# Two-block mixer and expert network on one core: root and reciprocal of the norm sums taken on 2 or 8 columns, with tokens on partitions, and spread again by TensorE

## The edit

Norms 1, 5, 6 and 7 and both head norms form their sums with tokens on partitions: the squares are the weights, and a few columns of ones move through them. For the four norms this gives two useful columns (two groups of 128 tokens), for the head norm eight (two groups of tokens, four heads). ScalarE and VectorE take root and reciprocal of these columns alone, and TensorE then spreads them over all partitions into bank 4 by matmuls with the broadcast column as weights and the identity moving (`spread_rstd`, and eight such matmuls for a head norm). The apply step reads the spread values from PSUM. Norms 0, 2, 3 and 4 stay.

The number and place of the `keep_busy` matmuls change: 14 become 4 before and 4 after the spread in norms 1 and 5, 10 become 4 and 4 in norm 6, and 8 become 4 in the output projection. In the head norm's stage the order changes as well. ScalarE copies the attention output from PSUM to `mix` (a new instruction), takes the root before, not after, it makes the high halves 2 and 3 of its order, and applies Silu before them too. VectorE takes the reciprocal before the low halves 2 and 3. TensorE forms the head sums ahead of the modulation step (`ADA2_TAIL`, empty in layer 0, one step in layer 1).

```diff
@@ -604,6 +604,8 @@
         SQ_AT = {0: 0, 1: 4, 3: 12, 4: 24, 5: 32, 6: 40, 7: 48}
         SQ_D_AT = {0: 0, 1: 4, 3: 10, 4: 16, 5: 22, 6: 28, 7: 34}
         SS_BANK = {0: 4, 1: 0, 3: 4, 4: 4, 5: 0, 6: 4, 7: 0}
+        COMPACT, O_RSTD = {1: 1, 5: 3, 6: 5, 7: 6}, (2, 4)
+        rstd_ps = PB[4][:, T:N2]
         SS_AT = {0: 0, 1: 1, 3: 4, 4: 5, 5: 7, 6: 8, 7: 9}
 
 
@@ -933,6 +935,14 @@
                     order = range(KT)
                 else:
                     order = [0, 1, 2, 3, 7, 4] if k == 3 else [0, 7]
+                if k in COMPACT:
+                    pe.wait_ge(S("sq_d"), SQ_D_AT[k] + 6)
+                    pe.wait_ge(S("sq_a"), SQ_AT[k] + KT)
+                    for tt in range(2):
+                        for x, t in enumerate(order):
+                            m = mm(PB[SS_BANK[k]][:, 2 * tt:2 * tt + 2], sq[:, t, tt * P:(tt + 1) * P], ones[:, 0:2], x == 0, x == 1)
+                    m.then_inc(S("ss"), 1)
+                    return
                 for x, t in enumerate(order):
                     if k == 0:
                         pe.wait_ge(S("sq_a"), min(t + 1, 4))
@@ -948,6 +958,13 @@
                         pe.wait_ge(S("sq_a"), SQ_AT[k] + KT)
                     m = mm(PB[SS_BANK[k]][:, 0:n], ones, sq[:, t, 0:n], x == 0, x == len(order) - 1)
                 m.then_inc(S("ss"), 1)
+
+            def spread_rstd(k):
+
+                pe.wait_ge(S("rstd"), COMPACT[k])
+                for tt in range(2):
+                    m = mm(rstd_ps[:, tt * P:(tt + 1) * P], rs[:, tt:tt + 1].to_broadcast([P, P]), ident)
+                m.then_inc(S("rstd_ps"), 1)
 
             def keep_busy(n, bank):
 
@@ -1261,7 +1278,9 @@
 
             keep_busy(6, 1)
             norm_sums(1, T)
-            keep_busy(14, 1)
+            keep_busy(4, 1)
+            spread_rstd(1)
+            keep_busy(4, 1)
             pe.wait_ge(S("tile_out_D"), tiles.owner.count("D"))
             for k in range(KT):
                 pe.wait_ge(S("h_a"), k + 1)
@@ -1522,7 +1541,9 @@
                 norm_sums(k0, N2 if layer == 0 else T)
 
                 if layer:
-                    keep_busy(14, 5)
+                    keep_busy(4, 5)
+                    spread_rstd(5)
+                    keep_busy(4, 5)
 
                 def layer_norm_sums(r):
 
@@ -1680,20 +1701,34 @@
                 pair_product(20, ts, MIX_ORDER[0], hb, True, False)
                 weigh_values(len(units) - 1)
                 pair_product(20, ts, MIX_ORDER[1], hb + 1, False, False)
+                pe.wait_ge(S("osq_ready"), layer + 2)
+                for m_ in range(2):
+                    for tt in range(2):
+                        c_ = 2 * (2 * m_ + tt)
+                        m = mm(PB[4][:, c_:c_ + 2], tc[:, m_, tt * P:(tt + 1) * P], c2("ones64", P)[:, 0:P:64])
+                m.then_inc(S("oss_ps"), 1)
                 for n in ADA2_TAIL[layer]:
                     ada_step(n)
-                pe.wait_ge(S("osq_ready"), layer + 2)
-                mm(PB[4], c2("ones64", P), tc).then_inc(S("oss_ps"), 1)
+                pe.wait_ge(S("rstd"), O_RSTD[layer])
+                for m_ in range(2):
+                    for tt in range(2):
+                        n = 2 * m_ + tt
+                        for x in range(2):
+                            m = mm(PB[4][64 * x:64 * x + 64, n * P:(n + 1) * P],
+                                   rs[:, T + 2 * n + x:T + 2 * n + x + 1].to_broadcast([P, 64]), ident)
+                m.then_inc(S("rstd_ps"), 1)
                 for x in range(2, KT):
                     if x == 4:
                         ada_cols(ADA2_LAST[layer])
-                        keep_busy(8, 5)
+                        keep_busy(4, 5)
                     pair_product(20, ts, MIX_ORDER[x], hb + x, False, x == KT - 1)
                 for q in range(2, KT):
                     unit_product(20 + q, nf, False, "D")
                 norm_sums(k0 + 1, nf)
                 if layer:
-                    keep_busy(10, 5)
+                    keep_busy(4, 5)
+                    spread_rstd(6)
+                    keep_busy(4, 5)
                 if layer == 0:
                     for k in range(KT):
                         pe.wait_ge(S("cx_sq"), k + 1)
@@ -1741,6 +1776,7 @@
                     mlp_pe(i, False)
                 if layer:
                     norm_sums(7, T)
+                    spread_rstd(7)
 
         NORM_SETS = [(0, 0, 8), (0, 1, 32), (1, 3, 8), (1, 5, 32), (2, 4, 8), (2, 6, 32)]
 
@@ -1766,7 +1802,11 @@
             def norm_sqrt(k, n):
                 A(rm[:, 9:10], eps_t, ACT.Sqrt)
                 act.wait_ge(S("ss"), SS_AT[k] + 1)
-                A(rs[:, 0:n], PB[SS_BANK[k]][:, 0:n], ACT.Sqrt, bias=eps_t, scale=1.0 / D).then_inc(S("rms"), 1)
+                if k in COMPACT:
+                    sums, n = PB[SS_BANK[k]][:, 0:4].rearrange("p (a b) -> p a b", b=2)[:, :, 0], 2
+                else:
+                    sums = PB[SS_BANK[k]][:, 0:n]
+                A(rs[:, 0:n], sums, ACT.Sqrt, bias=eps_t, scale=1.0 / D).then_inc(S("rms"), 1)
 
             def norm_shift(k):
                 a = NORMS[k][0]
@@ -2154,17 +2194,18 @@
                         h_high(MIX_ORDER[:2])
                 act.wait_ge(S("pv_ps"), u0 + len(units))
                 A(tc, PB[6][:, :].rearrange("p (a b) -> p a b", a=2), ACT.Square).then_inc(S("osq_ready"), 1)
+                A(mix[:, 2:4, 0:nf], PB[6][:, :].rearrange("p (a b) -> p a b", a=2), ACT.Copy)
                 for g in ADA2_TAIL[layer]:
                     ada2_out(g)
-                act.wait_ge(S("yc_ready"), layer + 1)
-                h_high(MIX_ORDER[2:4])
                 act.wait_ge(S("oss_ps"), layer + 2)
-                A(rs, PB[4], ACT.Sqrt, bias=eps_t, scale=1.0 / 64).then_inc(S("o_rms"), 1)
+                A(rs[:, T:T + 8], PB[4][:, 0:8], ACT.Sqrt, bias=eps_t, scale=1.0 / 64).then_inc(S("o_rms"), 1)
                 act.wait_ge(S("ln_out"), layer + 2)
                 for m_ in range(2):
                     i_ = A(mix[:, m_, 0:nf], acca[:, m_, 0:nf], ACT.Silu,
                            bias=v2(layer, "lab", 2)[:, m_:m_ + 1], scale=v2(layer, "lag", 2)[:, m_:m_ + 1])
                 i_.then_inc(S("ya_ready"), 1)
+                act.wait_ge(S("yc_ready"), layer + 1)
+                h_high(MIX_ORDER[2:4])
                 act.wait_ge(S("ya_ready"), layer + 1)
                 h_high(MIX_ORDER[4:6])
                 act.wait_ge(S("mix2_ready"), layer + 1)
@@ -2229,7 +2270,7 @@
                 return V.tensor_tensor(o, a, b, op)
 
             def norm_apply(k, n, first=0, last_=KT):
-                rstd = rs
+                rstd = rstd_ps if k in COMPACT else rs
                 a, w, _ = NORMS[k]
                 if a is None:
                     for t in range(KT):
@@ -2264,7 +2305,11 @@
 
             def norm_rest(k, n):
                 dve.wait_ge(S("rms"), SS_AT[k] + 1)
-                link(V.reciprocal(rs[:, 0:n], rs[:, 0:n]))
+                if k in COMPACT:
+                    V.reciprocal(rs[:, 0:2], rs[:, 0:2]).then_inc(S("rstd"), 1)
+                    dve.wait_ge(S("rstd_ps"), COMPACT[k])
+                else:
+                    link(V.reciprocal(rs[:, 0:n], rs[:, 0:n]))
                 return norm_apply(k, n)
 
             def add_square(k, t):
@@ -2956,13 +3001,14 @@
                             bc(v2(layer, "sgb", 2, P)[:, gt, :], 1, [P, nt, P]), ALU.add)
                 link(i_)
                 tt(mix[:, 4:6, 0:nf], mix[:, 4:6, 0:nf], uf[:, :, 0:nf], ALU.mult).then_inc(S("yc_ready"), 1)
+                dve.wait_ge(S("o_rms"), layer + 1)
+                V.reciprocal(rs[:, T:T + 8], rs[:, T:T + 8]).then_inc(S("rstd"), 1)
                 h_low(2)
                 h_low(3)
-                dve.wait_ge(S("o_rms"), layer + 1)
-                link(V.reciprocal(rs, rs))
+                dve.wait_ge(S("rstd_ps"), O_RSTD[layer])
                 for m_ in range(2):
-                    i_ = V.scalar_tensor_tensor(mix[:, 2 + m_, 0:nf], PB[6][:, m_ * T:(m_ + 1) * T], s4[:, 62:63],
-                                                rs[:, m_ * T:(m_ + 1) * T], ALU.mult, ALU.mult)
+                    i_ = V.scalar_tensor_tensor(mix[:, 2 + m_, 0:nf], mix[:, 2 + m_, 0:nf], s4[:, 62:63],
+                                                PB[4][:, m_ * T:(m_ + 1) * T], ALU.mult, ALU.mult)
                 i_.then_inc(S("mix2_ready"), 1)
                 for x in range(4, KT):
                     h_low(x)
```

## What the kernel has to compute

```python
def rms_norm(x, g):                       # over the 1024 features of each token
    return x * lax.rsqrt(jnp.mean(x * x, axis=-1, keepdims=True) + EPS) * g

x = first_mixer(x)                                                    # first block
h2 = rms_norm(x, norm2_w) * (1.0 + mod[:, 4]) + mod[:, 3]             # norm 1
x = x + mod[:, 5] * expert_choice_ffn(h2, ...)
x = rms_norm(x, final_norm_w)                                         # norm 2
for l in range(2):                                                    # second block
    hx = modulate(rms_norm(x, norm1_g[l]), shift, scale)              # norms 3, 5
    zx = hx @ w_in[l]
    ...
    o = rms_norm(o, subln_g) * (1.0 - lam_init)    # head norm: over the 64 features of each of 4 heads
    x = x + gate * (concatenate([y_a, y_b, y_c, y_d], axis=-1) @ w_out[l])
    h = modulate(rms_norm(x, norm2_g[l]), shift2, scale2)             # norms 4, 6
    x = x + gate2 * (square(relu(h @ w1[l])) @ w2[l])
return rms_norm(x, final_g)                                           # norm 7
```

## Baseline

| | |
|---|---|
| median of 3 executions | 1766.49 us (1764.10 to 1768.05) |
| profiled execution | 1765.97 us, span 1763.7 us |
| TensorE matmul (PE) busy | 1646.3 us, 93% |
| VectorE (DVE) busy | 872.1 us, 49% |
| ScalarE (ACT) busy | 539.5 us, 31% |
| DMA | mean 299 GB/s; 415 to 426 GB/s in slices 9 to 24 of 40 |
| chain that ended last | PE 62%, DMA 28%, DVE 8%, ACT 1%, issue 1% |

### Profiler output for the unedited kernel

How to read it: one execution, slowest core, us unless ns; L and a number is a source line. 1 busy time by engine, 2 the same in 40 slices (tenths; PEclk the granted TensorE clock), 3 DMA queues, 4 the chain that set the end, 5 groups by cost and what they waited for, 6 DMA issues and landing times.

```text
span 1763.7 us, 30353 instructions
## 1 busy us (share of the span) xinstructions
PE 1646.3 (93%) x12960; PEld 1253.2 (71%) x12960; DVE 872.1 (49%) x1604; ACT 539.5 (31%) x943; POOL 59.1 (3%) x112
## 2 busy tenths in 40 slices
PE   6999999999999889998999997999999999999997
PEld 3789766555555455555555555968999988699997
DVE  4414554324652211221112126987777887777776
ACT  3224422401310100000000004456444544454443
POOL 0000001100000000000000000000000000000000
PEclk9999999999999999999999998999999999999999
DMA  9953768999999999999999998463444353645430
GB/s 388 367 217 120 278 248 335 379 424 425 423 425 424 426 422 425 424 425 424 424 425 424 425 425 333 168 239 144 168 176 182 143 215 113 255 150 183 186 143 24
DMA packets 65587, 526.57 MB, mean 299 GB/s; under 512 B 6458, under 2 KB 15930, under 8 KB 28352
## 3 DMA queue, kind: packets, MB, share of 16 engines
q1 hardware_dynamic: 51312, 471.18, 65.7%
q0 software_dynamic: 14160, 53.70, 7.6%
HBM read 523.81 MB, written 1.05 MB: 298 GB/s over the span
## 4 chain that ended last, share of the span: by engine, by line
PE 62%; DMA 28%; DVE 8%; ACT 1%; issue 1%; SPq 0%; DVEq 0%
PE bank L878 61%; DMA big<-in_w_exp_down 10%; DMA big<-in_w_exp_gate 8%; DMA big<-in_w_exp_up 6%; DMA big<-in_w_ada 2%; DVE big L2830 1%; DMA big<-in_ada_half 1%; DVE w_lo L2229 1%; DVE big L2229 1%; DMA big<-in_ada_w 1%; DVE big L2887 1%; DVE big L2267 0%; DVE big L2962 0%; DVE big L2572 0%; ACT w_hi L2065 0%
## 5 line engine op out<-in xcount | busy, mean ns | idle before, releaser
L878 PE MATMUL bank<-big 128*32 128x352 f32 (+10 forms) x7388 | 960.9, 414 | 92.8 <-DMA big<-in_w_exp_down 34.1
L878 PEld LDWEIGHTS bank<-big 128*32 128x32 f32 (+4 forms) x7388 | 577.6, 141 | 457.7 <-issue 278.6
L878 PE MATMUL bank<-h_lo,w_hi 128*128 128x256 f32 x1552 | 442.5, 285 | 0.0
L878 PE MATMUL bank<-h_hi,w_hi 128*128 128x256 f32 x1408 | 402.8, 286 | 11.5 <-DVE h_lo L2260 8.5
L878 PE MATMUL bank<-h_hi,w_lo 128*128 128x256 f32 x1408 | 399.7, 284 | 0.0
L2229 DVE TENSOR_TENSOR w_lo<-big,w_hi 128x1024 fp32r<-128x1024 f32 x212 | 258.0, 1224 | 137.1 <-ACT w_hi L2197 56.0
L878 PEld LDWEIGHTS bank<-h_lo,w_hi 128*128 128x128 f32 x1552 | 297.1, 191 | 0.7
L878 PEld LDWEIGHTS bank<-h_hi,w_hi 128*128 128x128 f32 x1408 | 269.1, 191 | 16.3 <-issue 10.3
L878 PEld LDWEIGHTS bank<-h_hi,w_lo 128*128 128x128 f32 x1408 | 269.8, 192 | 0.7
L2229 DVE TENSOR_TENSOR big<-big 128x256 f32<-128x256 f32 (+6 forms) x219 | 113.3, 525 | 176.2 <-ACT big L2041 131.8
L2197 ACT ACTIVATE w_hi<-big 128x1024 fp32r<-128x1024 f32 x120 | 126.6, 1055 | 96.8 <-PE bank L878 96.8
(11 more groups left out here) (251 smaller groups left out, 1092.3 us busy)
## 6 DMA issues: line engine op xcount, KB each, us to landing
big<-in_w_exp_gate SPq DMA_DIRECT2D x64, 1408.0 KB, 22.0
big<-in_w_exp_up SPq DMA_DIRECT2D x64, 1408.0 KB, 21.5
big<-in_w_exp_down SPq DMA_DIRECT2D x48, 1536.0 KB, 22.6
big<-in_mlp_w SPq DMA_DIRECT2D x32, 2048.0 KB, 7.8
big<-in_w_in SPq DMA_DIRECT2D x17, 2048.0 KB, 12.2
big<-in_u_w POOLq DMA_DIRECT2D x64, 512.0 KB, 9.2
big<-in_w_ada SPq DMA_DIRECT2D x12, 2048.0 KB, 13.0
big<-in_ada_w SPq DMA_DIRECT2D x12, 2048.0 KB, 9.3
```

The lines of the kernel that those rows point to most:

```text
L878: return nc.tensor.matmul(o, l, r, start=start, stop=stop)
```

## Expected

The prediction priced each norm by what ends before its first apply. Gains of 4.4 us at four norms less 2.0 us lost at the head norms gave a 2.4 us gain: 1764.0 us, range 1760.5 to 1767.0 us.

## On the chip

Run time stayed within half a per cent, up by 0.18%.

The changed kernel takes 1768.95 us (median of 35 executions, 1764.36 to 1770.53 us); the kernel before takes 1765.64 us (35 executions, 1763.08 to 1768.42 us). The ratio is 1.0018 with a 95% interval of 1.0012 to 1.0023: slower by 3.2 us (2.1 to 4.1 us). The profiled execution of the changed kernel took 1767.25 us, 1.7 us less than its median.

What follows compares the result with a forecast made beforehand.

Steps and rivals of the forecast that it cites:

- The norms' sum: Norms 1, 5, 6 and 7: shorter chains before the first apply gain 4.4 us together.
- The split: Gain by norm: norm 7 about 1.4 us, norm 6 1.2 us, norms 5 and 1 0.9 us each.
- The delay by the new order: Head norms: TensorE reaches the next product about 0.9 us later in layer 0, 1.1 us in layer 1.
- The start of the products of halves 2 and 3: Head norms: behind table load and Silu, TensorE starts these products some 3.2 us later than before.
- The rival: Fewer fillers let TensorE's clock fall at three gaps, about 1.7 us each, giving 1769 us; chance of slower 0.06.

## Looking back

### Why the prediction was wrong

**The main cause.** The forecast was 1764.0 us, a gain; measured were 1768.95 us, a loss of 3.2 us. In both head norms the change makes halves 2 and 3 of the output projection wait on ScalarE behind the load of Silu's table (1.28 us) and Silu (1.09 us). TensorE is idle for 1.84 us, and behind this wait its clock fell from 2.4 to 1.2 GHz in layer 1 of the profiled execution. Two lines of ScalarE moved, so that these halves come ahead of the table load, took the kernel from a ratio of 1.0018 to 0.9968 (1761.37 us). Seven filler matmuls in the idle wait alone, with the halves as late as in the change, took it to 0.9987 (1764.75 us). Filling the idle wait so gave back 5.5 us, more than the net loss of 3.2 us: with the wait filled the change gains 2.3 us.

**The norms' sum was right in size.** The forecast gave the four norms a gain of 4.4 us together. The four norms changed alone took 1761.54 us, ratio 0.9976 (0.9967 to 0.9986), a gain of 4.2 us (0.0024 of 1765.45 us, the median of the kernel before beside it). The split was less good. From the last residual write to the first apply, norm 1 went from 4.50 to 3.59 us (0.9 forecast, 0.91 measured) and norm 7 from 4.45 to 3.48 us (1.4 forecast, 0.97 measured): the spread took 0.72 us where 0.6 us were forecast, the sums began 1.08 instead of 0.92 us after the last residual write, the spread's two hand-overs between engines, 0.04 and 0.03 us, were not counted, and root and sums each saved 0.04 us less than forecast. Norm 6 went from 5.16 to 4.65 us in the changed kernel, and to 4.24 us with the four norms changed alone (1.2 forecast, 0.51 and 0.92 measured). In the changed kernel's profile norm 5 lost, 4.83 to 5.72 us (a gain of 0.9 us was forecast); its sums, fillers and spread ran at 1.2 GHz. With the four norms changed alone, where the clock was lowered there too, it took 4.53 us.

**The delay by the new order was right.** The forecast was that TensorE reaches the product behind the fillers 0.9 us later in layer 0 and 1.1 us later in layer 1, though VectorE's reciprocal of 512 columns, 3.35 us, shrinks to 0.20 us. Each head norm's stage is counted here from the start of TensorE's stretch ahead of the wait to the end of the output projection. With seven fillers in the wait and the clock at 1.00 the stages are longer than before by 0.82 and 0.97 us. The start of the products of halves 2 and 3 moved as forecast too: 13.50 us after the stage's start in layer 0 (1181.37 to 1194.87 us) against 10.22 us before (1182.95 to 1193.17 us), 3.3 us where 3.2 us were forecast.

**The step that failed: the wait was counted as a delay alone.** The prediction had TensorE start the products of halves 2 and 3 some 3.2 us later than before, and its sum charged that wait only with the delay of the product behind the fillers, 2.0 us for both layers. The sum put at nothing what TensorE's clock does behind such a wait; the clock stood only beside it, as an unlikely rival. Before, TensorE stood idle for 1.32 us, behind its fillers; now it stands idle for 0.60 us (0.90 us in layer 1), works 1.09 us on the spread and stands idle again for 1.84 us, with the fillers behind all of it. The head norms changed alone took 1773.26 us (1.0042), a loss of 7.4 us instead of 2.0. In layer 1 of that kernel the clock is 1.00 up to the end of the wait and falls about 0.5 us behind it, as in the changed kernel. Of the 7.4 us the delay accounts for 0.82 and 0.97 us and the fall behind that wait for some 1.5 us. Another 1.5 us lie at a second gap in layer 1, told under what stays open; the rest was not traced to a cause.

**The rival had the effect and the wrong place.** The way to the slower side was named as the clock falling at three gaps with fewer fillers, with 1769 us as its time, at a chance of 0.06. The time is what came, and in part by luck, since the fall was seen behind a wait that the rival did not name. But giving the norms and the output projection as many fillers as before made it worse, 1772.29 us (1.0041). In the head norms these four fillers stand behind the wait, where they also run at 1.2 GHz; the seven fillers in the wait took the kernel to 0.9987. So it is their place and not their number that counts. The chance was too low: the kernel before already showed such a fall, at norm 6, where TensorE resumed behind a wait of 2.51 us and had a mean clock of 0.52 over the next 2.6 us.

```profile
1568.38 0.44 PE L878 MATMUL bank<-h_hi,w_hi 128*128 128x256 f32 x1 [2.51 <-DVE h_lo L2260]
...
1568.40:1571.00 2.60, 2.60 (x13) 2.60 (x14) 2.60 (x8) 1.53 (x3) 0.00 (x0) 0.52 0.82 347
```

**Why a gap does not always cost the same.** The 1.84 us of idle time were followed by 1.2 GHz in layer 1 of the changed kernel and not in layer 0. In the kernel with more fillers behind the wait, the same waits of 0.59 and 1.84 us in layer 0 were followed by 1.2 GHz. Norm 5 shows it too: a wait of 3.61 us left the clock at 1.00 in the profile before, and the kernel with the heads changed alone, whose norm 5 is that of before with the same 3.61 us, fell to 0.50 there. The Trainium skill, "TensorE: Matmul & The Clock Gate", section "What's actually happening", says that the array falls to half rate after idle time, and that the judging of this runs freely and does not restart with the kernel, so the moment of change differs. With that the traces agree in so far as the same wait of 3.61 us was followed once by 1.00 and once by 0.50. As these runs read, a change like this one moves the odds of a fall at each gap; the odds themselves were not measured, and the median over many executions shows them better than one profile.

**What stays open.** The profile of the changed kernel shows one stretch at the lower clock behind a head norm, worth 1.55 us, while filling the wait gave 5.5 us in time. So the effect of the filling is measured, but most of its path is not seen in a trace. The profiled execution was 1.7 us faster than the median, and the kernel with more fillers behind the wait shows such a stretch in layer 0 as well, so a typical execution probably has more of them; that was not seen directly.

A second gap came with the changed head norms and is not explained. Near 1509 us, in layer 1, TensorE waits for the loads of the modulation weights. In the kernel before it is idle there twice for 0.87 us; in the changed kernel it is idle once for 1.75 us, and the clock is at 0.50 behind it. From the end of that wait to the start of the second head norm's stage it then takes 16.58 us instead of 15.11 us. All kernels with changed head norms have this one wait, of 1.72 to 1.90 us, and only the one with the filled wait held its clock there; the kernel with the four norms alone has the two short ones. The kernel with the two lines moved has the fall too and is the fastest of all, so it is a cost beside the head norm's wait and not a part of it. Why the two waits became one was not tested.

### What to carry to other kernels

When a serial step of another engine gets shorter, look at what stands in line behind it on the engine that feeds TensorE: here a table load and Silu were put ahead of two tiles that TensorE needed first, and the 3.2 us taken off VectorE's reciprocal gave nothing. With these tiles made first, the same short reciprocal made the two stages 1.10 and 0.95 us shorter than before. Count each wait of TensorE twice, once for the delay and once for the clock behind it, and put fillers inside a wait, not behind it. Taking sums with tokens on partitions is worth it on its own (0.9976 for four norms); with the head norms in a good order the ratio was 0.9968, but the two intervals overlap, so that further gain is not clear of noise.

### What the runs showed of the hardware

Idle times of 0.90 and 1.83 us, with 1.09 us of work between them, were followed in layer 1 of the changed kernel by 1.2 GHz, about 0.5 us after TensorE had resumed, and matmul instructions of 256 columns then started 0.21 us apart instead of 0.12 us. Idle times of 0.60 and 1.84 us in layer 0 of the same execution were not.

Eight float32 matmuls onto 64 columns of the array, as sixteen instructions that go by turns to the lower and the upper half, took 1.09 us; eight instructions (four matmuls) with 128-wide weights and two moving columns took 1.00 to 1.04 us. So the four small sums cost nearly what the two with 256 columns cost (1.15 us). This suggests that an instruction with few moving columns is priced by its weight columns, 64 or 128; no run here varied them alone.

A switch of ScalarE's table cost 1.28 us and no more: Silu started at 1192.96 us, 0.02 us after the load's end. The Trainium skill, "ScalarE: Activation LUTs", section "What ACT_TABLE_LOAD costs", gives about 1283 ns for the load, which the trace confirms, and about 1380 ns of drain on top, which this trace does not show; the measurement decides.
